# Weight sums of the fast down projection moved to VectorE, in rounds of six pairs

### Which function is being tuned?

```python
# x1 is (512, 2048), w_up (2048, 8192), w_down (8192, 2048), all float32
h2 = rms_norm(x1, norm_mlp_pre)
a = relu(h2 @ w_up)
x = x1 + rms_norm((a * a) @ w_down, norm_mlp_post)
```

### What does the change do?

A round has six pairs instead of four; five rounds cover 30 pairs in 120 sets. The signs of the block sums are chosen so that two weight sums of a set share one operand, which one VectorE operation adds to a pair of blocks (`two_sums`); the third sum of a second set is a VectorE operation too (`third_sum`). GpSimd forms no weight sums any more; it combines the accumulators of each `cb` once its rounds are over. The last two pairs are multiplied by plain block products (eight instead of seven a pair and `cb`), added to the combined accumulators. The second half of the columns comes out by tiles of 128 tokens, each with its own sum, square, root and store; the last tile is done in halves of 512 columns. The last two pairs need no sums of `a`.

```diff
-N_ROUND, N_SET = 8, 128
+N_ROUND, PER, N_SET = 5, 6, 120
...
-            def weight_sums(s):
...
-                if is_first(s):
-                    b12, b11, b22 = raw
-                    ptt(TS[:, t0], b12, b22, ALU.subtract)
-                    ptt(TS[:, t0 + 1], b11, b12, ALU.add).then_inc(wd_sum, 1)
-                else:
-                    b11, b22, b21 = raw
-                    ptt(TS[:, t0], b11, b22, ALU.add)
-                    ptt(TS[:, t0 + 1], b21, b11, ALU.subtract).then_inc(wd_sum, 1)
-                    pool.wait_ge(wd_lo, 2 * s)
-                    ptt(TS2[:], b21, b22, ALU.add).then_inc(wd_sum, 1)
...
+            COMBINE = ((S22, S12, ALU.add), (S22, S21, ALU.subtract), (S12, S5, ALU.add), (S22, S11, ALU.add),
+                       (S21, S4, ALU.add), (S11, S4, ALU.add), (S11, S7, ALU.add), (S11, S5, ALU.subtract))
+            def combine(cb, i):
...
+                ptt(x[:, o], x[:, o], x[:, y], op).then_inc(block_ready, 1)
...
+            def two_sums(s):
+                o, raw, pair_ = pair_sums(s)
+                one = raw[:, 0:1] if is_first(s) else raw[:, 2:3]
+                v.wait_ge(wd_landed[s % 3], 16 * (s // 3 + 1))
+                if s >= 2:
+                    v.wait_ge(wd_lo, 2 * s - 2)
...
+                tt(o[:], one.to_broadcast([P, 2, T]), pair_, ALU.add).then_inc(wd_sum, 1)
+            def third_sum(s):
...
+                tt(T3[n % 2][:], RAWD[s % 3][:, 0], RAWD[s % 3][:, 1], ALU.subtract).then_inc(wd_third, 1)
...
             for s in range(N_SET):
-                last = s >= N_SET - 16
+                if s + 3 < N_SET:
+                    two_sums(s + 3)
+                    if not is_first(s + 3):
+                        third_sum(s + 3)
                 n = len(products_of(s))
                 for half, js in enumerate((range(0, 2), range(2, n))):
...
+                    for j in js if s % PER == PER - 1 else ():
+                        gather(s, j)
+                    down_lo(s + 2, half)
...
+            def half_sum(m):
+                t = TT_N - 1
+                v.wait_ge(tail_done, t + m + 1)
+                link_to(tt(last_rows(t)[:, m], plain_banks(t)[:, m], last_rows(t)[:, m], ALU.add), row_sum, t + m + 1)
+                tt(scaled_rows(t)[:, m], last_rows(t)[:, m], G3L[:, m], ALU.mult)
...
+            for t in range(TT_N - 1):
+                v.wait_ge(tail_done, t + 1)
+                link_to(tt(last_rows(t), plain_banks(t), last_rows(t), ALU.add), row_sum, t + 1)
...
+            for cb in range(2):
+                for c in range(2):
+                    rows_out(t, cb, slice(c, c + 1))
...
+            def plain(s, kh, i, q, o, first, last):
+                w, b = WHOLE[kh][i % 2], set_buffer(s)
+                return down_mm(o, AF[s % 2].bitcast(F32R), 2 * kh + i // 2, slice(q * P, q * P + P),
+                               WHD[b][:, w], WLD[b][:, w], first, last)
...
+            for t in range(TT_N):
+                for n in range(2):
...
+                    for kk in range(2):
+                        for kh in range(2):
+                            ins = plain(s + 2 + kk, kh, 2 * (t // 2) + n, t % 2, plain_banks(t)[:, n],
+                                        kk + kh == 0, kk + kh == 2)
+                    if t == TT_N - 1 or n == 1:
+                        ins.then_inc(tail_done, 1)
```

### Where does the old version spend its time?

The page is one execution under the profiler, slowest core; times in us unless marked ns, Lnnn a source line. Parts: engine busy times, 40 slices in busy tenths (PEclk is TensorE's granted clock), DMA queues, the critical chain, the costliest instruction groups (busy, mean ns, idle before and its releaser), DMA issues.

```text
span 2479.6 us, 30028 instructions
## 1 busy us (share of the span) xinstructions
PE 2412.3 (97%) x11482; PEld 1956.1 (79%) x11482; DVE 1553.5 (63%) x1775; ACT 812.7 (33%) x1073; POOL 953.2 (38%) x771
## 2 busy tenths in 40 slices
PE   9999999999999999999999999999999999999984
PEld 7866887877888888898888888888777878778763
DVE  8875688896434432364444444444478788787887
ACT  5145223333422222252222222222233333333332
POOL 1120334440000000002222222222399999999985
PEclk9999999999999999999999999999999999999997
DMA  6431333443434453344565455555476777667733
GB/s 222 113 115 52 114 121 107 132 124 102 127 95 151 142 182 101 103 169 174 191 249 219 169 189 182 191 187 174 168 254 230 265 282 252 230 228 282 273 126 148
DMA packets 98557, 430.04 MB, mean 173 GB/s; under 512 B 19552, under 2 KB 19616, under 8 KB 88448
## 3 DMA queue, kind: packets, MB, share of 16 engines
q1 hardware_dynamic: 65392, 266.89, 32.3%
q0 software_dynamic: 10432, 80.12, 9.2%
q10 hardware_dynamic: 22608, 81.31, 8.9%
HBM read 350.62 MB, written 77.66 MB: 173 GB/s over the span
## 4 chain that ended last, share of the span: by engine, by line
PE 75%; POOL 10%; DVE 10%; ACT 2%; issue 2%; DMA 1%; ACTq 0%; DVEq 0%; POOLq 0%
PE main L1840 20%; PE main L1842 20%; PE main L1841 20%; DVE wd_lo L1716 5%; DVE mlp_acc L1727 3%; POOL wd_sums L576 3%; POOL wd_sum_third L579 2%; POOL wd_sums L572 2%; POOL wd_sums L577 2%; POOL wd_sums L573 1%; ACT wd_hi L990 1%; PE side L2058 1%; PE side L2060 1%; PE side L2059 1%; PE main L2058 1%
## 5 line engine op out<-in xcount | busy, mean ns | idle before, releaser
L1840 PE MATMUL main<-h_hi,w_hi 128*128 128x512 f32 x1792 | 704.3, 393 | 2.2 <-DVE h_lo L1085 2.1
L1842 PE MATMUL main<-h_hi,w_lo 128*128 128x512 f32 x1792 | 697.9, 389 | 0.0
L1841 PE MATMUL main<-h_lo,w_hi 128*128 128x512 f32 x1792 | 697.6, 389 | 0.0
L1069 DVE TENSOR_TENSOR w_lo<-w_raw,w_hi 128x1024 fp32r<-128x1024 f32 x307 | 383.4, 1261 | 299.6 <-ACT w_hi L621 293.1
L621 ACT ACTIVATE w_hi<-w_raw 128x1024 fp32r<-128x1024 f32 x307 | 317.5, 1053 | 422.7 <-PE main L1842 320.4
L1840 PEld LDWEIGHTS main<-h_hi,w_hi 128*128 128x128 f32 x1792 | 336.4, 188 | 77.3 <-issue 4.8
L1842 PEld LDWEIGHTS main<-h_hi,w_lo 128*128 128x128 f32 x1792 | 336.3, 188 | 70.7
L1841 PEld LDWEIGHTS main<-h_lo,w_hi 128*128 128x128 f32 x1792 | 336.5, 188 | 67.9
L1716 DVE TENSOR_TENSOR wd_lo<-wd_sums,wd_hi 128x1024 fp32r<-128x1024 f32 x128 | 210.4, 1644 | 105.5 <-ACT wd_hi L994 65.6
L555 POOL TENSOR_TENSOR a_blocks<-a_blocks 128x512 f32<-128x512 f32 x32 | 42.2, 1319 | 400.1 <-DVE a_blocks L1669 400.1
L1668 DVE TENSOR_TENSOR a_blocks<-main,rstd_mlp 128x1024 f32<-128x1024 f32 x32 | 39.2, 1224 | 213.7 <-PE main L1842 205.1
(11 more groups left out here) (362 smaller groups left out, 4427.2 us busy)
## 6 DMA issues: line engine op xcount, KB each, us to landing
w_raw<-wstream SPq DMA_DIRECT2D x307, 512.0 KB, 3.6
wd_raw<-wdown SPq DMA_DIRECT2D x128, 768.0 KB, 5.3
a_scratch<-a_blocks_hi_lo POOLq DMA_DIRECT2D x32, 1792.0 KB, 8.7
a_first_group<-a_scratch ACTq DMA_DIRECT2D x32, 1024.0 KB, 7.6
a_second_group<-a_scratch ACTq DMA_DIRECT2D x32, 768.0 KB, 7.2
gate_scratch<-gate_stage ACTq DMA_DIRECT2D x16, 512.0 KB, 4.0
gate_attn<-gate_scratch POOLq DMA_DIRECT2D x8, 512.0 KB, 3.6
gate_ssm<-gate_scratch POOLq DMA_DIRECT2D x8, 512.0 KB, 4.4
```

Source lines behind the costliest of these rows:

```text
L1069: tt(WL[:, s], RAW[:, s], WH[:, s].bitcast(F32), ALU.subtract).then_inc(lo_ready, 1)
L1840: mm(o, wh, xh[:, k0 + k], start=first and k == 0, stop=False)
L1841: mm(o, wh, xl[:, k0 + k], start=False, stop=False)
L1842: ins = mm(o, wl, xh[:, k0 + k], start=False, stop=last and k == 3)
```

### How fast was the old version?

| what | value |
|---|---|
| time, median of 3 | 2479.56 us (2478.64 to 2480.72) |
| the profiled execution's own time | 2481.26 us |
| its span | 2479.6 us |
| busy: PE | 2412.3 us (97%) |
| busy: DVE | 1553.5 us (63%) |
| busy: ACT | 812.7 us (33%) |
| busy: POOL | 953.2 us (38%) |

### What was predicted before the run?

TensorE was taken to bound the down projection, with 66 us lost in gaps. Gains of 49 us there and 12 us at the end, less 5 us for plain products, gave 56 us: 2424 us, range 2410 to 2443 us.

### What happened to the run time?

Change in run time: -1.2%.

The changed kernel takes 2449.34 us (median of 4 runs, 2447.19 to 2449.54) against 2479.85 us beside it: a ratio of 0.9875, interval 0.9858 to 0.9892. It is faster by 30.5 us, where 56 us were forecast, and its time lies above the stated range of 2410 to 2443 us.

What follows compares the result with a forecast made beforehand.

Steps and rivals of the forecast that it cites:

- The end, forecast at about 9 us: Behind the last matmul: only half a tile's work and a store remain, about 9 us instead of 21.3, 12 us gained.
- Plain products, 5.4 us more: Last two pairs, down projection: 192 matmuls where 168 stood, 24 x 0.2267 = 5.4 us lost.
- VectorE just keeps up, and 17 us of lost time remain: Groups of six sets: VectorE 25.1 us against 32.6 of matmuls, then 23.9 against 24.5; 17 of 66 us stay lost.
- 17 us left: Down projection: of TensorE's 66 us lost, 17 us remain, most in second groups, so 49 us gained.
- the 66 us that were lost before: Down projection before the change: 675 us against 609 us of matmuls; late weights, late bank evictions and a sinking clock.
- That the granted clock would stay up: Down projection: clock sinking to 0.79 near the end was listed among the 66 us lost, with no size of its own.
- That the sums on GpSimd cost TensorE time all through the stage: Down projection: GpSimd, busy 185 of 200 us with weight sums, makes weights and evictions late, part of 66 us lost.
- That taking them from GpSimd gains by itself: Down projection: sums moved to VectorE at 1.14 us a set, evictions falling from 112 to 70; together 49 us gained.
- The way to a slower time, VectorE at 1.6 us an operation without GpSimd: Five rounds: roughly 430 VectorE operations take 690 us against 571 us of matmuls, ending near 2526 us; slower had chance 0.03.
- The forecast's 1.14 us from one start to the next: VectorE's pitch for a full-size operation running alone at the end, used for its work in every group of sets.

### Why was the prediction right in direction and wrong in size?

The main cause of the 30 us, in one sentence: the work behind the last matmul shrank from 21.3 to 9.3 us, and the sums on VectorE together with the longer rounds, which make the room for them there, cut TensorE's lost time from 66 to 41 us, at a price of 5.6 us for plain products. Lost time is the time of the down projection less its matmuls at 0.2267 us each, their pace in dense flow. Of the 25 us that are missing from the forecast, 22 have one cause as well: the combining of the accumulators, which the change leaves to GpSimd, stretches VectorE's operations from 1.23 to 3.3 us while VectorE has no room left, and TensorE loses 23.1 us in the last three groups of sets. With that combining cut to a few columns the changed kernel took 2427.1 us, 3 us from the forecast of 2424, and the whole stage lost 16.6 us.

Point by point:

- *The end, forecast at about 9 us.* It took 9.3 us: right. The last half tile's sum starts 0.2 us behind the last matmul, and square, root and four short outputs follow.
- *Plain products, 5.4 us more.* Right: 192 matmuls took 43.7 us, 0.2 us over their dense time, so 5.6 us more.
- *VectorE just keeps up, and 17 us of lost time remain.* Up to the last three groups this was right: 17.8 us were lost, with operations of 1.22 us. As forecast most of it fell at second groups (those with three products): 10.9 us are waits at their start for evicting adds, which bring the products of the group before from PSUM to the accumulator. **The step that failed** is that it stood for the whole stage, as if GpSimd were idle to the end. The diff gives GpSimd sixteen combining operations, which measured 3.06 us each; eleven of them run while sets are still multiplied. Beside them a VectorE operation on 1024 columns takes 3.2 to 3.4 us, and three to five such in a row outlast the weights that TensorE has in hand. The term "17 us left" should have been 41. The same oversight stands in the 66 us that were lost before: they were put down to late weights, evictions and the clock, but with its combining cut to a few columns the kernel before took 2457.9 us, so 22 us of its time came with work that the change does not remove.
- *That the granted clock would stay up* (the forecast gives it no loss of its own). It did not. After an idle of 5.3 us the matmuls start 0.43 us apart instead of 0.227 for about ten of them, some 2 us; the granted clock there, from 2304.4 to 2308.3 us, was 0.50, the lower of its two levels. From 2280 to 2400 us it was 0.93. With the combining cut down it was 1.00. The waits of TensorE for VectorE's remainders in these groups add up to 15 of the 23.1 us (5.3, 0.7, 0.3, 3.6 and 5.3); most of the rest is this, behind each of the three long ones.
- *That the sums on GpSimd cost TensorE time all through the stage.* Right: with them cut to a few columns the kernel before took 2435.9 us, and TensorE had no gap from 1900 to 2280 us.
- *That taking them from GpSimd gains by itself.* Wrong as an implication. With the sums moved to VectorE and nothing else changed the kernel took 2485.5 us, no gain: VectorE was busy for 350 of 380 us and delayed the evictions itself. In these runs the move pays only with fewer evictions. In rounds of three instead of six the changed kernel took 2471.7 us, 22 us more, with VectorE at 362 of 380 us. Even in rounds of six the sums are not free: with them cut down the changed kernel took 2414.9 us.
- *The way to a slower time, VectorE at 1.6 us an operation without GpSimd.* It did not come: from 1900 to 2280 us, with GpSimd idle, the remainders took 1.22 us. The forecast's 1.14 us from one start to the next was read off evicting adds, which GpSimd does not stretch (1.21 us beside it); it held for remainders and sums as well.

Two things had to meet for the loss. With the combining in full size but the sums cut down, VectorE was busy for 240 instead of 328 of 380 us, and the last three groups lost 1.0 us. With the combining done by VectorE instead, all its operations stayed at 1.22 us and the kernel took 2437.6 us: the collision on its own was worth 12 us, the combining work on a full VectorE 10 us. That split holds for the place where I put the work; another place was not tried. Nor was it measured apart how much of the gain in the last groups (38.0 to 23.1 us) is due to the plain products that now stand behind them, and how much to the sums leaving GpSimd. And no run had rounds of six with the sums left on GpSimd. In the kernel before, a round lost 1.4 us for each half of the columns from 1900 to 2280 us, waiting for evictions; with some eight or nine such losses ahead of the last groups instead of fourteen, about 8 us of the 10.4 us gained there (28.2 to 17.8 us) could come from the longer rounds alone. That is an estimate, and whether the moved sums were needed for that part stays open.

The Trainium skill, GPSIMD Engine Reference, section "Key points", says that GpSimd shares its SBUF interfaces with VectorE and contends with VectorE instructions that have two SBUF inputs. The trace agrees: remainders and sums, with both inputs in SBUF, went from 1.23 to 3.3 us, while the evicting adds, with one input in PSUM, took 1.21 us in the kernel before with GpSimd busy for 350 of 380 us.

### What carries over to other kernels?

When work is moved off an engine, go through the diff for what stays on it: sixteen operations at the end cost 22 us after 320 others had been removed. Reckon an engine's room group by group, evictions included, before it is given work; here the move alone took 2485.5 us, no gain, and it paid together with longer rounds, which cut the evictions from 112 to 70. An experiment that cuts an operation to a few columns and leaves its waits tells in one run what that operation costs the bound engine.

### What did the hardware show that I had not expected?

A VectorE operation beside GpSimd is not slowed by a share but held until the GpSimd operation beside it ends. These are GpSimd's first three combining operations in the changed kernel, one by one:

```profile
2293.88 2.77 POOL L635 TENSOR_TENSOR mlp_acc<-mlp_acc 128x1024 f32<-128x1024 f32 x1 [505.27 <-DVE mlp_acc L1789]
2296.80 3.16 POOL L635 TENSOR_TENSOR mlp_acc<-mlp_acc 128x1024 f32<-128x1024 f32 x1
2300.10 2.60 POOL L635 TENSOR_TENSOR mlp_acc<-mlp_acc 128x1024 f32<-128x1024 f32 x1
```

They end at 2296.65, 2299.96 and 2302.70 us. The VectorE operations that had started beside them (3.23, 2.85 and 3.36 us) end 1.08, 0.55 and 1.09 us later, about the time that 1024, 512 and 1024 columns take alone (1.23, 0.69 and 1.23 us). GpSimd in its turn ends 2.2 to 2.3 us after the VectorE operation before it: the two take turns. Size does not matter to the wait: with the sums cut down, a VectorE operation on 16 columns, 0.17 us alone, took 2.19 us and ended 0.04 us after GpSimd's:

```profile
2279.91 2.77 POOL L635 TENSOR_TENSOR mlp_acc<-mlp_acc 128x1024 f32<-128x1024 f32 x1 [491.20 <-DVE mlp_acc L1791]
2280.53 2.19 DVE L1763 TENSOR_TENSOR wd_sums<-wd_raw 128x16 f32<-128x16 f32 x1
```

In these traces the sums and remainders, with both inputs in SBUF, are held, and the evicting adds, with one input in PSUM, are not. In the kernel before, from 1900 to 2280 us, with GpSimd busy for 350 us of it, the remainders and the evicting adds of the same size stand side by side in VectorE's groups:

```profile
L1716 DVE TENSOR_TENSOR wd_lo<-wd_sums,wd_hi 128x1024 fp32r<-128x1024 f32 x77 | 122.5, 1590 | 60.7 <-ACT wd_hi L994 38.2 <-ACT wd_hi L990 20.8
...
L1727 DVE TENSOR_TENSOR mlp_acc<-main,mlp_acc 128x1024 f32<-128x1024 f32 x34 | 40.6, 1212 | 0.0
```
